# A threshold search with one dependent instruction per step, a bracket from segment maxima, and a second staging tile

## The chip, the cores and the metric

The kernel runs on all 8 cores of one Trainium2 chip. The time is the device time of the slowest core, in microseconds (us); smaller is better. The cores don't talk to each other: each computes its own eight blocks of 128 prompt tokens and one of the eight sample tokens.

## The reference, cut to what matters

One decoder layer with two mixers. The part that the change is about is the selection of keys in mixer A: every query has an index score for each key, keys later than the query are excluded, and softmax attention runs over the 256 keys with the highest score.

```
s = einsum('bthd,bsd->bths', q_idx, k_idx) * (IDX_DIM ** -0.5)
score = einsum('bths,bth->bts', relu(s), w_idx)
score = where(admissible, score, -inf)
_, idx = top_k(score, 256)
# attention of 8 heads (2 kv heads) over the gathered keys
```

Around it: RMSNorm and one wide input projection (queries, keys, values, index queries, gates g_a and g_b, and so on), a gated MLP branch with a spatial mix over 128 positions, two output projections merged by sigmoid gates, an output projection, a residual and a final RMSNorm.

## The kernel before

Each core has one program per engine, written out by hand; the order of the code is the order of each engine's queue, and semaphores (class `Signal`: `up` at the producer, `at` at the waiter) join them. The stages follow each other: norms and keys and values of all 4096 tokens, then the query projections together with the sample token's own selection, then the search and attention stage, then the MLP branch, the two output projections and the final norm. The change lies in the search and attention stage, about 440 to 1066 us of the profile.

**Blocks.** `OWN` = 8 blocks of 128 queries, i = 0 to 7; block i sees 512(i+1) keys in i+1 groups of 512. For a block, PE computes index scores per group in 8 pairs of matmuls (`idx_scores`, L916), ACT applies ReLU (`relu`, L1320), and PE sums the heads with their weights into PSUM bank 4 (`idx_sum`, L932). ACT copies the bank to `accs[i % 2]` (`score_copy`, L1373) once a group is done. PE sums at j = 1 of the next group only when that copy is done (`score_act`).

**The search.** DVE looks for the threshold between the 256th and 257th score of each query (a query is a partition) by bisection. `setup` takes the maximum and minimum of all scores, adds the penalty `pen` (1e6 for keys after the query) in the last group for the minimum and subtracts it for the maximum, and `bracket` makes of them a lower bound `lo0`, the width `w0`, the widths `HK` halved 1 to 17 times and the first threshold `TC[0]`. Each of the 16 steps (`iterate`) is a count and two small instructions, each waiting for the one before:

```
cnt = sum(acc >= TC[k])                      # L1805, whole row, with its accumulator read
tmpc = (cnt >= 255.5) * HK[k]                # L1808
TC[k+1] = (tmpc - HK[k+1]) + TC[k]           # L1810
```

`mask` (L1816, L1820) writes 0 or -1 for every key into `negm`, and PE adds it times 30000 to the attention scores (L1048), so that unselected keys vanish in the softmax. Attention of block i: PE computes scores of a tile of 128 keys and 4 heads (L1047, L1048), ACT takes the exponential (`exps`, L1338), PE multiplies by the values (`att_pv`, L1064); 4(i+1) tiles for each of two head groups g. The first group accumulates in banks 5 and 6, the second in banks 7 and 4. DVE divides by the sums (`normalise`, L1827 and L1832), PE transposes (`att_out`, L1072) and DVE copies to `oaT` (`out_copy`, L1838).

**The order.** PE: index scores of block i+1, then attention of block i, and so on. For blocks 3 to 6 (`ahead`) the first two score tiles of attention i go ahead of the last `idx_sum` of block i+1, and ACT's copy of that last group stands behind the first exponential. The transposes of the second head group of block i are in the third pair of block i+2's index scores. DVE: mask of block i, setup of block i+1, then `before_norm[i][g]` steps of block i+1 ahead of each normalisation (1+2, 1+1, 1+2, 2+2, 2+3, 2+3, 3+3), the copies, and all remaining steps.

**Filling work.** While ACT is busy with ReLUs, PE works at 24 units f of projections that are needed later (`fill_step` L967, `fill_unit` L876). Units 0 to 15 are gate columns: ACT takes the tanh in three column parts (`third_out`, L1349) into the one staging tile `stgf`, and SP writes the parts to the DRAM tensor `spill_g` (L512), from where the last stages read them. Each part waits until the same part of the unit before has left (`out_sp`). Unit 0 is spread over block 1's index scores. Units 1 and 2 (`early_unit` = 1, `EARLY` = 2) run in one piece between the index scores of block 1 and the attention of block 0; that attention begins when unit 2 is emptied, as it needs its banks. Pool loads the weights.

Of the kernel before, what the change touches and what calls it, by code (L numbers as in the profile page):

```python
# [6 lines left out]
F32 = mybir.dt.float32  # L7
# [13 lines left out]
OWN = 8  # L21
# [3 lines left out]
NIT = 16  # L25
TOPK = 256
# [35 lines left out]
def emit(nc, table):  # L62
# [77 lines left out]
    pow2 = small(o, 128, F32); o += 128  # L140
# [132 lines left out]
    stgf = buf(160.5, 4 * (TOK + 1), F32)  # L273
    stg = [buf(160.5 + i * 2, 2 * KB) for i in range(2)]
# [4 lines left out]
    HK = bs[:, 0:NIT + 1]  # L279
    TC = bs[:, 32:32 + NIT + 2]  # L280
    cnt = bs[:, 64:65]
    tmpc = bs[:, 65:66]
    rmax = bs[:, 66:67]
    rmin = bs[:, 67:68]
    rmin2 = bs[:, 68:69]
    rmax2 = bs[:, 71:72]
    lo0 = bs[:, 69:70]
# [20 lines left out]
    gB = buf(176.625, 4 * (TOK + 1), F32)  # L308
    junkv = buf(178.5, 2 * KB)
# [52 lines left out]
    score_act = sig("score_act")  # L362
    self_dve = sig("self_dve")
# [86 lines left out]

    def unit_banks(f):
# [31 lines left out]
    def sp_program(sp):  # L483
# [25 lines left out]
        for f in range(16):  # L509
            for t in range(3):  # L510
                sp.wait_ge(fill_act.sem, fill_act.at((f, t)))
                sp.dma_start(out=spill_g[f][:, SPL[t]:SPL[t + 1]], in_=stgf[:, SPL[t]:SPL[t + 1]]).then_inc(out_sp[t].sem, out_sp[t].up(f))  # L512
# [38 lines left out]
    def pool_program(pool):  # L551
# [12 lines left out]
        for k in range(NIT + 1):  # L564
            pool.memset(pow2[:, k:k + 1], float(2.0 ** -(k + 1)))
        pool.memset(epsc[:, 0:1], 1e-6)
# [144 lines left out]
    def pe_program(pe):  # L711
# [207 lines left out]
        def idx_sum(i, kg, j):  # L919
# [4 lines left out]
            if j == 1 and gn >= 1:  # L924
                pe.wait_ge(score_act.sem, score_act.at(gn - 1))
# [125 lines left out]
        def att_pv(i, g, kb):  # L1051
# [175 lines left out]
    def act_program(act):  # L1227
# [94 lines left out]
        def exps(i):  # L1322
# [3 lines left out]
            for t in attn_tiles(i):  # L1326
# [40 lines left out]
        def score_copy(i, kg):  # L1367
# [5 lines left out]
            act.copy(out=accs[i % 2][:, kg * 512:(kg + 1) * 512], in_=ps[4][:, 0:512]).then_inc(score_act.sem, score_act.up(gn))  # L1373

        def idx_block(i):
# [13 lines left out]
            if not (i >= 1 and ahead(i - 1)):  # L1389
                score_copy(i, i)  # L1390
# [91 lines left out]
    def dve_program(dve):  # L1482
# [24 lines left out]
        def key_penalty():  # L1507
# [3 lines left out]
            for par in range(2):  # L1511
                ins = dve.tensor_scalar(out=pen[:, par * 512:(par + 1) * 512], in0=kposb[:, par * 512:(par + 1) * 512], scalar1=qrel[:, par:par + 1],
                                        scalar2=CBIG, op0=ALU.is_gt, op1=ALU.mult)
# [249 lines left out]
        def bracket():  # L1763
# [3 lines left out]
            v = done(dve.tensor_scalar(out=w0, in0=w0, scalar1=float(2.0 ** -10), scalar2=1e-3, op0=ALU.mult, op1=ALU.add))  # L1767
# [394 lines left out]
```

## Time and profile before

| | us |
|---|---|
| median of 3 runs | 1593.94 |
| the fastest of them | 1593.45 |
| the profiled execution, device time | 1592.17 |
| its slowest core (core 6), first to last instruction | 1591.1 |
| its fastest core (core 1) | 1579.9 |

All durations and moments in this document come from the profiled execution, on its slowest core; moments count from the span's start. The 1.1 us between span and device time lie around the program. PE is TensorE's matmuls, PEld its weight loads, DVE VectorE, ACT ScalarE, POOL GpSimd and SP SyncE. An idle time is given in brackets in the timeline, with the instruction whose end released the engine.

### The profile page before, as it was taken

Reading aid. Unit: us, or ns where it says so; the run is one execution under the profiler, and the core shown is the slowest. Engines: PE = TensorE matmul, PEld = TensorE weight load, DVE = VectorE, ACT = ScalarE, POOL = GpSimd, SP = SyncE. Lnnn points to the kernel's source line nnn. Section 1 sums busy time; section 2 is a strip of 40 time slices with the busy share of each in tenths; the row PEclk is TensorE's granted clock in tenths of the full one; section 3 lists DMA queues with packets and bytes.
Section 4 is the critical chain, followed back from the end, with each engine's and each line's share of the span. In section 5 each row is a group of like instructions: output and inputs, shape, how many; then the busy total and the mean of one; then the engine's idle time right before and its main releaser. Section 6 shows DMA issues by size and latency. Waiting matters only on the chain.

```text
span 1591.1 us, 30187 instructions; the slowest of 8 cores (1579.9 to 1591.1 us)
## 1 busy us (share of the span) xinstructions
PE 1494.7 (94%) x10866; PEld 857.0 (54%) x10866; DVE 869.6 (55%) x1543; ACT 752.0 (47%) x1234; POOL 158.3 (10%) x315
## 2 busy tenths in 40 slices
PE   4999989999997979999999999999999999999997
PEld 2666656666643434435344356664666666666443
DVE  3887730015775788889878889626310222332334
ACT  3766622210166779799899993474221100000212
POOL 1232231100010000000000000101000111110000
PEclk9999999999999989999999999999999999999999
DMA  8898736743243211111120213931344888884542
GB/s 187 270 270 249 216 69 95 117 75 59 38 73 62 45 27 27 28 31 25 32 50 6 54 23 64 166 105 27 66 72 76 128 150 154 151 146 82 185 152 113
DMA packets 46369, 157.73 MB, mean 99 GB/s; under 512 B 6393, under 2 KB 13068, under 8 KB 39951
## 3 DMA queue, kind: packets, MB, share of 16 engines
q0 software_dynamic: 28032, 89.68, 32.9%
q1 hardware_dynamic: 18194, 66.13, 13.4%
q8 instruction: 92, 1.51, 0.4%
q14 instruction: 51, 0.42, 0.1%
HBM read 197.17 MB, written 29.38 MB: 142 GB/s over the span
## 4 chain that ended last, share of the span: by engine, by line
PE 80%; DVE 8%; DMA 4%; issue 3%; ACT 3%; POOL 0%; DVEq 0%; ACTq 0%; SPq 0%; POOLq 0%
PE psall L876 36%; PE psall L744 7%; PE psall L916 6%; DVE arena L1805 5%; PE psall L1204 5%; PE psall L1064 4%; PE psall L967 4%; PE psall L1047 4%; PE psall L1048 4%; PE psall L1122 3%; PE psall L932 2%; PE psall L716 2%; PE psall L745 2%; DMA arena<-wkvki 2%; ACT arena L1320 1%
## 5 line engine op out<-in xcount | busy, mean ns | idle before, releaser
L876 PE MATMUL psall<-arena 128*128 128x352 bf16 x3984 | 607.8, 309 | 4.7 <-DVE arena L1578 1.7
L876 PEld LDWEIGHTS psall<-arena 128*128 128x128 bf16 x3984 | 380.4, 98 | 188.2 <-issue 5.8
L1805 DVE TENSOR_SCALAR_CACHE_REDUCE arena<-arena 128x512 uint8<-128x512 f32 (+7 forms) x128 | 334.3, 2611 | 14.6 <-DVE arena L1810 0.5
L1320 ACT ACTIVATE arena<-psall 128x1024 bf16<-128x1024 f32 x288 | 282.3, 1033 | 23.6 <-PE psall L916 20.3
L916 PE MATMUL psall<-arena 128*128 128x512 bf16 x576 | 172.9, 384 | 17.5 <-ACT arena L1320 14.2
L1338 ACT ACTIVATE arena<-psall 128x512 bf16<-128x512 f32 x288 | 170.4, 597 | 39.3 <-PE psall L1048 22.5
L744 PE MATMUL psall<-arena 128*128 128x512 bf16 x512 | 145.3, 384 | 10.6 <-ACT arena L1258 7.2
L967 PE MATMUL psall<-arena 128*128 128x352 bf16 (+1 forms) x672 | 140.9, 312 | 0.0
L1064 PEld LDWEIGHTS psall<-arena 128*128 128x128 bf16 x1152 | 87.8, 98 | 74.9 <-issue 13.4
L1047 PE MATMUL psall<-arena 128*128 128x512 bf16 x288 | 113.4, 394 | 11.9 <-ACT arena L1349 7.1
L1064 PE MATMUL psall<-arena 128*128 128x129 bf16 x1152 | 113.3, 221 | 2.6 <-ACT arena L1338 1.6
L745 PE MATMUL psall<-arena 128*128 128x128 bf16 x512 | 113.0, 221 | 0.0
L1048 PE MATMUL psall<-arena 128*128 128x512 bf16 x288 | 112.2, 389 | 0.0
L1204 PE MATMUL psall<-arena 128*128 128x512 bf16 x512 | 110.9, 379 | 0.0
L1448 ACT ACTIVATE arena<-psall 128x352 f32<-128x352 f32 (+1 forms) x48 | 18.4, 456 | 193.1 <-PE psall L876 193.0
L1962 DVE TENSOR_TENSOR arena<-psall,arena 128x352 f32<-128x352 f32 (+1 forms) x48 | 21.7, 507 | 147.6 <-PE psall L876 147.6
L967 PEld LDWEIGHTS psall<-arena 128*128 128x128 bf16 x672 | 55.6, 98 | 66.0 <-issue 29.9
L744 PEld LDWEIGHTS psall<-arena 128*128 128x128 bf16 x512 | 50.5, 99 | 73.8 <-issue 18.6
L916 PEld LDWEIGHTS psall<-arena 128*128 128x128 bf16 x576 | 46.3, 97 | 74.0 <-issue 57.6
L1204 PEld LDWEIGHTS psall<-arena 128*128 128x128 bf16 x512 | 50.0, 98 | 60.5 <-issue 0.8
L1491 DVE SCALAR_TENSOR_TENSOR arena<-arena 128x2048 bf16<-128x2048 f32 (+1 forms) x33 | 77.6, 2351 | 5.5 <-DVE arena L1487 5.2
L639 POOL DMA_DIRECT2D arena<-wfm x24 | 13.1, 546 | 560.8 <-PE psall L967 435.4
(290 smaller groups left out, 1425.3 us busy)
## 6 DMA issues: line engine op xcount, KB each, us to landing
arena<-x_all SPq DMA_DIRECT2D x40, 1024.0 KB, 8.2
arena<-wfm POOLq DMA_DIRECT2D x80, 512.0 KB, 6.4
arena<-spill_g SPq DMA_DIRECT2D x16, 512.5 KB, 8.9
arena<-wout POOLq DMA_DIRECT2D x16, 512.0 KB, 9.1
y_own<-arena POOLq DMA_DIRECT2D x8, 1024.0 KB, 4.2
spill_g<-arena SPq DMA_DIRECT2D x32, 176.0 KB, 3.8
knew<-arena POOLq DMA_DIRECT2D x32, 128.0 KB, 6.1
vnew<-arena POOLq DMA_DIRECT2D x32, 128.0 KB, 6.7
```

What stands on the lines that cost most here:

```text
L744: pe.matmul(ps[bKV][:, 0:512], lhsT=htb3[:, c, :], rhs=Wk3[:, c, 0:512], start=(c == 0), stop=(c == 15))
L745: ins = pe.matmul(ps[bKI][:, 0:128], lhsT=htb3[:, c, :], rhs=Wk3[:, c, 512:640], start=(c == 0), stop=(c == 15))
L876: ins = pe.matmul(ps[banks[t]][:, 0:SPL[t + 1] - SPL[t]], lhsT=w_c, rhs=src_c[:, SPL[t]:SPL[t + 1]], start=first, stop=last)
L916: ins = pe.matmul(ps[pa + u][:, 0:512], lhsT=qiT[:, t8 * 128:(t8 + 1) * 128], rhs=kiT_all[:, cols], start=True, stop=True)
L967: ins = pe.matmul(ps[unit_banks(f)[t]][:, 0:SPL[t + 1] - SPL[t]], lhsT=w3[:, c, :], rhs=hT3[:, c, SPL[t]:SPL[t + 1]], start=(c == 0), stop ...
L1047: pe.matmul(ps[bk][:, 0:512], lhsT=kT3[:, g, kb * 128:(kb + 1) * 128], rhs=qT3[:, 4 * g:4 * g + 4, tok], start=True, stop=False)
L1048: pe.matmul(ps[bk][:, 0:512], lhsT=negm[:, kb * 128:(kb + 1) * 128], rhs=identB4, start=False, stop=True).then_inc(att_pe.sem, att_pe.up(( ...
L1064: ins = pe.matmul(acc, lhsT=pt[:, u * 128:(u + 1) * 128], rhs=v4[:, kb, g, 0:129], start=(kb == 0 and u % 2 == 0), stop=(kb == nkb - 1), s ...
L1204: ins = pe.matmul(ps[banks[gi]][0:nparts, 0:512], lhsT=lhs_fn(c), rhs=v3(wo[gi][c // 4], 4)[:, c % 4, :], start=(c == 0), stop=(c == 15))
L1320: act.activation(out=Rb[n % 4], in_=psall[:, pa * 512:(pa + 2) * 512], func=AF.Relu).then_inc(idx_act.sem, idx_act.up(n))
L1338: act.activation(out=PT[n % 3], in_=ps[sbank(i, n - anum[(i, 0, 0)])][:, 0:512], func=AF.Exp, scale=SCALE).then_inc(att_act.sem, att_act.u ...
L1805: v = done(dve.tensor_scalar(out=jnk3[:, 0:span], in0=accs[i % 2][:, 0:span], scalar1=TC[:, k:k + 1], scalar2=None, op0=ALU.is_ge, op1=ALU ...
```

## The change

The search works on scores scaled by `UNIT` = 2^-40, so that thresholds are tiny beside any count. A step becomes:

```
nxt = [+h, -h] + TC[k]                       # 128x2, waits for nothing in the step
cnt = sum(acc >= TC[k]) - 255.5
TC[k+1] = max(min(cnt, nxt[0]), nxt[1])      # the only instruction behind the count
```

The steps' halves ± h are prepared per block in `STEP` from the constants `halving`. `bracket` has four instructions, three of them waited for, where it had six. The lower bound of the search for blocks 1 to 7 is the smallest of 256 segment maxima over the earlier groups (256 disjoint segments, so at least 256 scores reach it), and no longer the row's minimum, so one pass over the earlier groups goes. The last group of a block is no longer copied by ACT: DVE reads bank 4 itself and applies the penalty in the same instruction (signal `score_dve`), and PE waits for that before it writes the bank again, in `idx_sum` of the next block and in `att_pv` of the second head group. ACT's other score copies become activations with a scale. The second early unit (f = 2) has a staging tile of its own, `stge`, and its tanh no longer waits for the transfers of unit 1.

```diff
@@ pe_program, idx_sum
             if j == 1 and gn >= 1:
-                pe.wait_ge(score_act.sem, score_act.at(gn - 1))
+                if kg == 0:
+                    pe.wait_ge(score_dve.sem, score_dve.at(i - 1))
+                else:
+                    pe.wait_ge(score_act.sem, score_act.at(gn - 1))
@@ att_pv
+            if kb == 0 and g == 1 and i + 1 < OWN:
+                pe.wait_ge(score_dve.sem, score_dve.at(i + 1))
@@ act_program, exps
-                if t[1:] == (0, 0) and ahead(i):
-                    score_copy(i + 1, i + 1)
@@ third_out
-            if f >= 1:
+            if f >= 1 and f != early_unit + 1:
                 act.wait_ge(out_sp[t].sem, out_sp[t].at(f - 1))
-            act.activation(out=stgf[:, SPL[t]:SPL[t + 1]], in_=ps[unit_banks(f)[t]][:, 0:SPL[t + 1] - SPL[t]], func=AF.Tanh, scale=0.5).then_inc(
+            act.activation(out=unit_stage(f)[:, SPL[t]:SPL[t + 1]], in_=ps[unit_banks(f)[t]][:, 0:SPL[t + 1] - SPL[t]], func=AF.Tanh, scale=0.5).then_inc(
@@ act_program, idx_block
-            if not (i >= 1 and ahead(i - 1)):
-                score_copy(i, i)
@@ dve_program, bracket
-            v = done(dve.tensor_scalar(out=w0, in0=w0, scalar1=float(2.0 ** -10), scalar2=1e-3, op0=ALU.mult, op1=ALU.add))
-            dve.wait_ge(self_dve.sem, v)
-            v = done(dve.tensor_tensor(out=lo0, in0=rmin, in1=w0, op=ALU.subtract))
-            dve.wait_ge(self_dve.sem, v)
-            v = done(dve.tensor_tensor(out=w0, in0=rmax, in1=lo0, op=ALU.subtract))
-            dve.wait_ge(self_dve.sem, v)
-            v = done(dve.tensor_scalar(out=HK, in0=pow2[:, 0:NIT + 1], scalar1=w0, scalar2=None, op0=ALU.mult))
-            dve.wait_ge(self_dve.sem, v)
-            v = done(dve.tensor_tensor(out=TC[:, 0:1], in0=lo0, in1=HK[:, 0:1], op=ALU.add))
+            v = done(dve.tensor_scalar(out=w0, in0=w0, scalar1=float(1.0 + 2.0 ** -10), scalar2=1e-3 * UNIT, op0=ALU.mult, op1=ALU.add))
+            dve.wait_ge(self_dve.sem, v)
+            done(dve.tensor_scalar(out=bs[:, 0:2 * NIT], in0=halving.rearrange("p k s -> p (k s)"), scalar1=w0, scalar2=None, op0=ALU.mult))
+            v = done(dve.scalar_tensor_tensor(out=TC[:, 0:1], in0=w0, scalar=-0.5, in1=rmax, op0=ALU.mult, op1=ALU.add))
@@ setup, i > 0
-                dve.tensor_reduce(out=rmax2, in_=ac[:, 0:i * 512], axis=AX.X, op=ALU.max)
-                v = done(dve.tensor_reduce(out=rmin2, in_=ac[:, 0:i * 512], axis=AX.X, op=ALU.min))
+                v = done(dve.tensor_reduce(out=smax, in_=v3(ac[:, 0:i * 512], 256), axis=AX.X, op=ALU.max))
                 dve.wait_ge(self_dve.sem, v)
-            dve.wait_ge(score_act.sem, score_act.at(gnum[(i, i)]))
-            v = done(dve.tensor_tensor(out=ac[:, last], in0=ac[:, last], in1=pn, op=ALU.add))
-            dve.wait_ge(self_dve.sem, v)
-            v = done(dve.tensor_reduce(out=rmin, in_=ac[:, last], axis=AX.X, op=ALU.min))
-            dve.wait_ge(self_dve.sem, v)
-            v = done(dve.scalar_tensor_tensor(out=ac[:, last], in0=pn, scalar=-2.0, in1=ac[:, last], op0=ALU.mult, op1=ALU.add))
-            dve.wait_ge(self_dve.sem, v)
+                dve.tensor_reduce(out=rmin, in_=smax, axis=AX.X, op=ALU.min)
+                dve.tensor_reduce(out=rmax2, in_=smax, axis=AX.X, op=ALU.max)
+            dve.wait_ge(idx_pe.sem, idx_pe.at(("acc", 8 * gnum[(i, i)] + 7)))
+            ins = dve.scalar_tensor_tensor(out=ac[:, last], in0=ps[4][:, 0:512], scalar=UNIT, in1=pn, op0=ALU.mult,
+                                           op1=ALU.subtract if i > 0 else ALU.add)
+            ins.then_inc(score_dve.sem, score_dve.up(i))
...
@@ iterate
-            v = done(dve.tensor_scalar(out=jnk3[:, 0:span], in0=accs[i % 2][:, 0:span], scalar1=TC[:, k:k + 1], scalar2=None,
+            done(dve.tensor_scalar(out=nxt, in0=STEP[:, k, :], scalar1=TC[:, k:k + 1], scalar2=None, op0=ALU.add))
+            v = done(dve.tensor_scalar(out=jnk3[:, 0:span], in0=accs[i % 2][:, 0:span], scalar1=TC[:, k:k + 1], scalar2=0.5 - TOPK,
                                        op0=ALU.is_ge, op1=ALU.add, accum_out=cnt))
             dve.wait_ge(self_dve.sem, v)
-            v = done(dve.scalar_tensor_tensor(out=tmpc, in0=cnt, scalar=TOPK - 0.5, in1=HK[:, k:k + 1], op0=ALU.is_ge, op1=ALU.mult))
-            dve.wait_ge(self_dve.sem, v)
-            v = done(dve.scalar_tensor_tensor(out=TC[:, k + 1:k + 2], in0=tmpc, scalar=HK[:, k + 1:k + 2], in1=TC[:, k:k + 1],
-                                              op0=ALU.subtract, op1=ALU.add))
+            v = done(dve.tensor_scalar(out=TC[:, k + 1:k + 2], in0=cnt, scalar1=nxt[:, 0:1], scalar2=nxt[:, 1:2], op0=ALU.min, op1=ALU.max))
```

## Rows read from the trace of the kernel before

**Rows 1.** The page: the span of the slowest core.
```profile
span 1591.1 us, 30187 instructions; the slowest of 8 cores (1579.9 to 1591.1 us)
PE 1494.7 (94%) x10866; PEld 857.0 (54%) x10866; DVE 869.6 (55%) x1543; ACT 752.0 (47%) x1234; POOL 158.3 (10%) x315
```

**Rows 2.** Who waited for whom: us in total, times, longest.
```profile
PE psall L916 <- ACT arena L1320: 14.2, 29, 1.4
...
PE psall L1026 <- DVE arena L1820: 8.4, 1, 8.4
PE psall L1047 <- ACT arena L1349: 7.1, 1, 7.1
...
PE psall L1047 <- DVE arena L1820: 3.3, 1, 3.3
PE psall L1014 <- DVE arena L1820: 2.5, 1, 2.5
...
PE psall L932 <- DVE arena L1832: 1.7, 1, 1.7
...
ACT arena L1349 <- DMA spill_g<-arena: 12.9, 3, 10.3
```

**Rows 3.** Timeline around the early units: start, us, engine, line [idle before].
```profile
473.53 7.21 PE L876 MATMUL psall<-arena 128*128 128x352 bf16 x48 [1.38 <-ACT arena L1349]
...
487.82 0.58 PE L1047 MATMUL psall<-arena 128*128 128x512 bf16 x1 [7.08 <-ACT arena L1349]
```

**Rows 4.** Timeline of DVE, the first remaining step of block 3's search.
```profile
610.09 0.42 DVE L1838 COPY arena<-psall 128x512 bf16<-128x512 bf16 x1 [2.54 <-PE psall L1072]
610.43 2.33 DVE L1805 TENSOR_SCALAR_CACHE_REDUCE arena<-arena 128x2048 uint8<-128x2048 f32 x1
612.70 0.08 DVE L1805 DVE_READ_ACCUMULATOR arena<-arena 128x1 f32 x1
612.88 0.16 DVE L1808 SCALAR_TENSOR_TENSOR arena<-arena 128x1 f32<-128x1 f32 x1
613.16 0.22 DVE L1810 SCALAR_TENSOR_TENSOR arena<-arena 128x1 f32<-128x1 f32 x1
613.50 2.35 DVE L1805 TENSOR_SCALAR_CACHE_REDUCE arena<-arena 128x2048 uint8<-128x2048 f32 x1
```

**Rows 5.** Timeline of DVE in setup of block 3: neighbours without a wait.
```profile
592.88 0.16 DVE L1798 TENSOR_TENSOR arena<-arena 128x1 f32<-128x1 f32 x1
592.96 0.15 DVE L1799 TENSOR_TENSOR arena<-arena 128x1 f32<-128x1 f32 x1
```

**Rows 6.** Groups of DVE instructions by form: busy us, mean ns, idle before.
```profile
L1628 DVE TENSOR_REDUCE arena<-arena 128x32 f32<-128x512 f32 x4 | 2.7, 686 | 0.4
...
L1662 DVE TENSOR_SCALAR arena<-arena 128x3 f32<-128x3 f32 x8 | 1.8, 226 | 0.6
```

**Rows 7.** Timelines of ACT, PE and DVE around the attention of block 4.
```profile
730.28 0.59 ACT L1373 COPY arena<-psall 128x512 f32<-128x512 f32 x1
...
743.40 0.39 PE L1064 MATMUL psall<-arena 128*128 128x129 bf16 x4
...
746.91 0.24 DVE L1827 RECIPROCAL arena<-psall 128x2 f32<-128x2 f32 x2 [0.17 <-PE psall L1048]
...
760.47 0.24 DVE L1827 RECIPROCAL arena<-psall 128x2 f32<-128x2 f32 x2 [0.17 <-DVE arena L1810]
...
761.78 0.62 PE L932 MATMUL psall<-arena 128*32 128x512 bf16 x4 [1.74 <-DVE arena L1832]
...
768.53 0.40 PE L932 MATMUL psall<-arena 128*32 128x512 bf16 x4
...
770.58 0.40 PE L932 MATMUL psall<-arena 128*32 128x512 bf16 x4
```

**Rows 8.** Stretches behind two of the waits: busy us per engine, PEclk, DMA.
```profile
487.00:492.00 5.00, 4.18 (x18) 1.98 (x19) 0.00 (x0) 2.58 (x6) 0.00 (x0) 0.58 0.74 145
532.00:536.00 4.00, 4.00 (x21) 2.04 (x20) 3.41 (x7) 2.45 (x5) 0.00 (x0) 0.57 0.73 103
```

More of the change, by code:

```diff
@@ L139, in emit @@
     pen = small(o, 4096, F32); o += 4096
-    pow2 = small(o, 128, F32); o += 128
+    pow2 = small(o, 64, F32); o += 64
+    halving = small(o, 8 * NIT, F32).rearrange("p (k s) -> p k s", s=2); o += 8 * NIT
     qrel = small(o, 8, F32); o += 32
@@ L511, in sp_program @@
                 sp.wait_ge(fill_act.sem, fill_act.at((f, t)))
-                sp.dma_start(out=spill_g[f][:, SPL[t]:SPL[t + 1]], in_=stgf[:, SPL[t]:SPL[t + 1]]).then_inc(out_sp[t].sem, out_sp[t].up(f))
+                sp.dma_start(out=spill_g[f][:, SPL[t]:SPL[t + 1]], in_=unit_stage(f)[:, SPL[t]:SPL[t + 1]]).then_inc(out_sp[t].sem, out_sp[t].up(f))
         for f in range(16, 24):
@@ L563, in pool_program @@
         pool.iota(iota_i, pattern=[[1, 16]], base=0, channel_multiplier=0).then_inc(const_pool.sem, const_pool.up("iota"))
-        for k in range(NIT + 1):
+        for k in range(16):
             pool.memset(pow2[:, k:k + 1], float(2.0 ** -(k + 1)))
+        for k in range(NIT):
+            pool.memset(halving[:, k, 0:1], float(2.0 ** -(k + 2)))
+            pool.memset(halving[:, k, 1:2], -float(2.0 ** -(k + 2)))
         pool.memset(epsc[:, 0:1], 1e-6)
@@ L1372, in score_copy @@
                 act.wait_ge(mask_dve.sem, mask_dve.at(i - 2))
-            act.copy(out=accs[i % 2][:, kg * 512:(kg + 1) * 512], in_=ps[4][:, 0:512]).then_inc(score_act.sem, score_act.up(gn))
+            act.activation(out=accs[i % 2][:, kg * 512:(kg + 1) * 512], in_=ps[4][:, 0:512], func=AF.Copy, scale=UNIT).then_inc(
+                score_act.sem, score_act.up(gn))
         def idx_block(i):
@@ L1784, in setup @@
                 dve.wait_ge(score_act.sem, score_act.at(gnum[(i, i - 1)]))
[L1785 to L1786 removed]
+                v = done(dve.tensor_reduce(out=smax, in_=v3(ac[:, 0:i * 512], 256), axis=AX.X, op=ALU.max))
                 dve.wait_ge(self_dve.sem, v)
[L1788 to L1794 removed]
+                dve.tensor_reduce(out=rmin, in_=smax, axis=AX.X, op=ALU.min)
[4 more added lines that the diff above has]
+            ins.then_inc(score_dve.sem, score_dve.up(i))
+            dve.wait_ge(score_dve.sem, score_dve.at(i))
+            if i == 0:
+                v = done(dve.tensor_reduce(out=rmin, in_=ac[:, last], axis=AX.X, op=ALU.min))
+                dve.wait_ge(self_dve.sem, v)
+                v = done(dve.scalar_tensor_tensor(out=ac[:, last], in0=pn, scalar=-2.0, in1=ac[:, last], op0=ALU.mult, op1=ALU.add))
+                dve.wait_ge(self_dve.sem, v)
             v = done(dve.tensor_reduce(out=rmax, in_=ac[:, last], axis=AX.X, op=ALU.max))
@@ L1797, in setup @@
             if i > 0:
-                dve.tensor_tensor(out=rmin, in0=rmin, in1=rmin2, op=ALU.min)
                 v = done(dve.tensor_tensor(out=rmax, in0=rmax, in1=rmax2, op=ALU.max))
@@ L1815, in mask @@
             span = 512 * (i + 1)
-            v = done(dve.tensor_tensor(out=thr[:, i:i + 1], in0=TC[:, NIT:NIT + 1], in1=HK[:, NIT:NIT + 1], op=ALU.subtract))
+            v = done(dve.tensor_tensor(out=thr[:, i:i + 1], in0=TC[:, NIT:NIT + 1], in1=STEP[:, NIT - 1, 1:2], op=ALU.add))
             dve.wait_ge(self_dve.sem, v)
```

16 lines of the change are left out of this document (10 added, 6 removed).

## The prediction

> **What bounds the kernel now.** I read the page first: TensorE (PE) is busy 94% of the 1591.1 us span [rows 1], so an edit to the search on VectorE (DVE) is worth only what PE waits for it. The second view is therefore PE's list of waits [rows 2]. In the search stage (about 440 to 1066 us) it has three waits for a mask (L1820): 2.5 us before the attention of block 1 (L1014), 8.4 us before that of block 2 (L1026), 3.3 us before that of block 3 (L1047). One wait of 7.1 us is for ScalarE (ACT) at L1349, the tanh that empties an early projection unit into the staging tile. One of 1.7 us is for a normalisation (L1832). That is 23.0 us in all. The largest entry, 14.2 us in 29 pieces for the ReLU (L1320), is ACT's own pace and is touched only by a removed copy. The timelines say what each wait hangs on, and the windows what the clock does behind it.
>
> **What a search step costs.** In block 3's search a count starts at 610.43 and the next at 613.50, 3.07 us [rows 4]. The accumulator read ends at 612.78, so 0.72 us go to the two small dependent instructions L1808 and L1810 with their gaps: 0.10 + 0.16 + 0.12 + 0.22 + 0.12. The change puts one dependent instruction there, with two per-partition scalars, and one independent 128x2 instruction ahead of the count. A small instruction with no such scalar takes 0.16 (L1808), with one 0.22 to 0.23 (L1810, L1662) [rows 4, 6]; none with two is in the trace, and I take one more increment, 0.26 (bounds: 0.22, the second is free, and 0.34). The independent one takes 0.23 like L1662, but L1799, which waits for nothing, starts 0.08 after the 0.16 us L1798: two neighbours overlap by 0.08 [rows 5]. So it costs 0.15 (bounds 0.08 and 0.34, its whole length plus a gap). New overhead: 0.10 + 0.26 + 0.12 + 0.15 = 0.63. **A step saves 0.09 us**; the bounds give 0.20 saved (0.52) and 0.18 lost (0.90); the independent one dear alone gives 0.10 lost. The count's own length I hold unchanged: same elements, same form, one more immediate.
>
> The row shows two neighbours without a wait 0.08 us apart. The Trainium skill ("VectorE: DVE Perf Modes", section "The DRAIN you can't avoid") says that chaining instructions without semaphores saves nothing, because the next does not start until the pipe is empty. By that, the prepared thresholds would cost a full slot of 0.34 us and a step would become 0.10 us longer, its dear bound above; the 0.08 us of L1799 speak against it.
>
> **Where the steps lie.** Before each normalisation DVE runs a fixed number of steps of the next block (`before_norm`, unchanged), and after them it waits in `out_copy` for PE's transposes, 2.54 us in block 2 (610.09) [rows 4]. From there the remaining steps run, 13, 14 and 13 for blocks 1, 2 and 3, and end in the mask. So whatever `setup` saves ahead of that point is swallowed by this wait, and the mask of these blocks comes earlier, against PE, only by the remaining steps: 13 x 0.09 = 1.2, 14 x 0.09 = 1.3, 13 x 0.09 = 1.2 us. The waits of 2.5, 8.4 and 3.3 become 1.3, 7.1 and 2.1. Step saving on PE: **3.7 us** (with 0.20: 2.5 + 2.8 + 2.6 = 7.9; with 0.18 lost: -7.2). Later blocks have no mask wait, so their steps are worth nothing.
>
> **The second staging tile.** PE waits from 480.7 to 487.8 because the second early unit's tanh waits for the first one's three spill transfers to leave the one tile (12.9 us of ACT's wait in 3 pieces) [rows 2, 3]. With a tile of its own, the tanh can follow PE at once. What is left is ACT's own time; the same hand-over one unit earlier cost PE 1.38 us (473.53) [rows 3]. 7.1 - 1.4 = **5.7 us**. The mask of block 0 is no new wait: it precedes this point already, as L1820 is in no wait of that block. Behind the 7.1 us wait the granted clock is 0.58 for 5 us, that is largely the 1.2 GHz level, worth 0.42 x 5 = 2.1 us; the 48 matmuls behind the 1.38 us wait take 7.21 us, 0.15 each, which is full pace for 352 columns [rows 3, 8]. I count the **2.1 us** in full. After the wait for block 1's mask, which shrinks from 2.5 to 1.3 us, 0.43 x 4 = 1.7 us are lost likewise [rows 8]; I count half, **0.8 us**. At blocks 2 and 3 the remaining waits are over 2 us and I count nothing.
>
> **Setup.** For block 5: a min reduction over 2560 elements goes (1.15 ns each by the count's 2.35 us for 2048 [rows 4]: 2.9 us), and two 512-wide passes of 0.69 us and about three small dependent ones of 0.26 go; two 256-wide reductions come (under 0.69, about 0.42 each). The segmented reduction should cost what the plain one did: 512 elements into 32 results take 686 ns [rows 6]. Net about 4 us. It is worth something in one place only: at block 4 PE ends its first group with the matmuls of 743.40, DVE normalises at 746.91, three more steps follow, the second normalisation is at 760.47 and PE waits 1.74 us for it at 761.78 [rows 7]. With 4 us less ahead of it, the first normalisation moves to about 743.9, 3.0 earlier, and the second to 760.47 - 3.0 - 3 x 0.09 = 757.2, finished a good 1 us later, while PE needs it at 760.0. The wait goes (**1.7 us**), and with it the slow clock: L932 at 761.78 and 768.53 are 6.75 us apart for two intervals that take 2.05 each when warm (768.53 to 770.58) [rows 7], **2.6 us**. If the segmented reduction is dear, these 4.3 us stay.
>
> **ACT's copies.** The copy of the last score group (0.59 us, at 730.28 in the middle of block 4's first exponentials [rows 7]) moves to DVE, where the addition read the tile anyway. In blocks 3 to 6 I take half of each, 4 x 0.3, and once in full ahead of block 1's ReLUs: **1.8 us** (0 to 3).
>
> **New waits.** PE now waits for DVE's read of bank 4 at the second group of each attention and at L932 of the next block. What stands ahead of that read on DVE is the mask, the segment maxima and two short reductions: in block 4 some 4 us after the mask, while PE's first group runs for 20 tiles, to 743.40 [rows 7]. Cost zero. If the cover went, everything behind `att_pv` on PE would stand, one wait a block.
>
> **Sum.** 3.7 + 5.7 + 2.1 + 0.8 + 1.7 + 2.6 + 1.8 = **18.4 us**. The profiled execution took 1592.2 us, 1.8 below the median 1593.9; 1592.2 - 18.4 = 1573.8, on the median's scale **1575.5 us**, 1.2% faster. DVE is freed of much more (128 steps x 0.09 = 11.5 us, and seven min reductions over 512 x 28 elements in all, 16.5 us), most of it where nobody waits.
>
> **Rivals.** (1) Every wait goes and the clock with it: the 23.0 us of waits, 2.1 + 1.7 + 2.6 of clock as above, as much as 3.5 more behind blocks 2 and 3, and 3 of copies: 36 us, 1558. It needs the mask of block 2 8.4 us earlier, that is 0.6 us for each of 14 steps; the whole overhead of a step is 0.72, and one dependent instruction stays. Chance 0.07. (2) The independent instruction costs a full slot: steps 0.10 longer, 1575.5 + 3.7 + 4.0 + 0.8 = 1584. The 0.08 us of L1798 and L1799 speaks against [rows 5]; 0.13. It is the case that the page named above would have. (3) The spill wait only moves on: the third unit needs the first tile or its transfers still in flight, and the 5.7 + 2.1 us stay: 1583. For it: ACT waited up to 10.3 us for one of them; against: a whole attention lies between. 0.09. (4) **Slower**: the count with its offset runs longer. Without steps the gain is 14.7 us; 40 steps stand ahead of waiting masks, so from 0.37 us a step on the kernel is slower than now, and were the count at half its rate (1.07, 1.6, 2.1 us a step in blocks 1 to 3) the three masks alone cost 14 + 22 + 28 = 64 us: 1594 - 15 + 64 = 1643 or more, as later masks come late too. Nothing shows it, but no count with a second constant is in the trace. 0.04. (5) The change doesn't do what it says, as VectorE's new STT is dear or the segment maxima cost per segment: 4.3 us less, 1580, inside the main range; 0.05.
>
> **How the numbers follow.** Forecast 0.62. Its range: steps from 0.20 saved (4.2 us better, with 0.9 of clock) to 0.18 lost (as rival 2, 3 us more), copies 0 to 3, clock and block 4 in or out (6 us): 1567 to 1587, as not all of these fail together. Taking in rivals 2, 3 and 5 the range is 1562 to 1588. A difference of 2% (32 us) is about what this kernel's measurement can tell from none. Faster than that needs 1562 or less, rival 1 and a little: 0.08. Slower by 2%: rival 4, 0.04. Within: 0.88.
>
> **What would show it.** In the changed profile: steps of block 3 at 2.98 us; PE's wait for the mask of block 2 near 7 us, those of blocks 1 and 3 near 1.3 and 2; no spill wait of ACT, L1047's 7 us down to about 1.4; no L932 wait for L1832; the `out_copy` wait of DVE still 2 to 3 us, in full where setup saved. I am wrong if the mask waits vanish, if a step isn't shorter, or if the last exponentials or spill units wait anew.

## The result, and the profile after

The changed kernel takes 1576.06 us (median; 1575.91 to 1576.29) where the kernel before, run beside it, takes 1593.45. The ratio of the two is 0.9895, 95% interval 0.9873 to 0.9918: 17 us or 1.05% faster, the interval being 13 to 20 us. Now and then an execution of any kernel here falls into a slower state, in which the cores of one die show a lower granted clock; every time and ratio in this document leaves those executions out. The forecast was 1575.5. Its size held. Its terms held less well: the clock's was too small, above all behind the mask of block 3, and a loss at the very start was not in it at all.

The page of the changed kernel gives the span of its slowest core, core 5, which answers to [rows 1]. TensorE (PE) has its 10866 instructions as before. VectorE (DVE) has lost 21 us of work, while GpSimd (POOL) has 346 instructions where it had 315.

```profile
span 1574.8 us, 30010 instructions; the slowest of 8 cores (1568.5 to 1574.8 us)
...
PE 1487.8 (94%) x10866; PEld 855.5 (54%) x10866; DVE 848.1 (54%) x1513; ACT 747.1 (47%) x1226; POOL 158.2 (10%) x346
```

The cores' mean span fell from 1586.1 to 1571.5 us. To see where that lies I cut the span at two points: the first index matmul of the search stage (L916 before, L925 after) and the first matmul of the group that follows the stage (L1141, L1155). These are the lines' own views for PE of core 6, before:

```profile
L916 PE MATMUL psall<-arena x576: 376/377/634, 433.6 to 922.8; 128*128 128x512 bf16 x192
...
L1141 PE MATMUL psall<-arena x64: 272/273/283, 1064.7 to 1066.4; 128*32 128x256 bf16 x64
```

and after:

```profile
L925 PE MATMUL psall<-arena x538: 376/377/634, 437.7 to 905.4; 128*128 128x512 bf16 x180
...
L1155 PE MATMUL psall<-arena x64: 272/273/283, 1047.2 to 1048.8; 128*32 128x256 bf16 x64
```

("376/377/634" is the shortest, median and longest in ns; then come the first and the last start. That L925 has 538 instructions and not 576 is a gap in the trace: its 576 weight loads are all there.) On core 6 the stage took 631.1 us and now takes 609.5. It also **begins 4.1 us later**. Over the eight cores the stage went from 627.4 to 609.2 us in the mean, 18.2 less, and its start from 433.2 to 437.0, 3.8 more. Before, the cores' stages were spread from 622.3 to 631.5 us; after, from 607.3 to 609.9.

PE's list of waits on core 6 (us, times, longest) answers to [rows 2]:

```profile
PE psall L925 <- ACT arena L1334: 15.7, 32, 1.2
...
PE psall L1038 <- DVE arena L1827: 7.3, 1, 7.3
...
PE psall L753 <- DMA arena<-wkvki: 5.4, 3, 2.8
...
PE psall L1059 <- DVE arena L1827: 1.5, 1, 1.5
...
PE psall L1059 <- ACT arena L1361: 1.4, 1, 1.4
...
PE psall L1026 <- issue: 0.2, 1, 0.2
```

The mask waits (now L1827) are 7.3 us before block 2 and 1.5 before block 3. The one before block 1 is gone: 0.2 us of plain issue stand at L1026. PE's wait for the early unit's tanh (L1361, below called the spill wait) was 7.1 us and is 1.4, as at the unit before it. The wait of block 4's next group (L932, now L944) for the normalisation is in the list no more. The third row stood at 2.4 us before: PE's waits for the first weights.

### The profile page after: what moved, and what is told of

It reads as the page before. It is cut to its first block, busy times and chain, and to the rows that moved or that the text cites. A ratio compares the mean times of both kernels' runs of the same rounds, so it can differ in the third digit from the quotient of the medians.

```text
span 1574.8 us, 30010 instructions; the slowest of 8 cores (1568.5 to 1574.8 us)
## 1 busy us (share of the span) xinstructions
PE 1487.8 (94%) x10866; PEld 855.5 (54%) x10866; DVE 848.1 (54%) x1513; ACT 747.1 (47%) x1226; POOL 158.2 (10%) x346
## 4 chain that ended last, share of the span: by engine, by line
PE 85%; DVE 6%; ACT 3%; issue 3%; DMA 2%; POOL 0%; DVEq 0%; ACTq 0%; POOLq 0%
PE psall L885 36%; PE psall L753 7%; PE psall L1218 7%; PE psall L925 6%; PE psall L979 5%; PE psall L1078 4%; PE psall L1059 4%; PE psall L1060 4%; PE psall L1136 4%; DVE arena L1815 3%; PE psall L944 2%; PE psall L754 2%; PE psall L725 2%; DMA arena<-wkvki 1%; ACT arena L1334 1%
## 5 line engine op out<-in xcount | busy, mean ns | idle before, releaser
L925 PE MATMUL psall<-arena 128*128 128x512 bf16 x576 | 170.5, 380 | 18.4 <-ACT arena L1334 14.9
L1459 ACT ACTIVATE arena<-psall 128x352 f32<-128x352 f32 (+1 forms) x48 | 18.4, 456 | 193.1 <-PE psall L885 193.0
L925 PEld LDWEIGHTS psall<-arena 128*128 128x128 bf16 x576 | 45.8, 96 | 74.4 <-issue 58.7
```

Of the source, the lines that this page charges most:

```text
L925: ins = pe.matmul(ps[pa + u][:, 0:512], lhsT=qiT[:, t8 * 128:(t8 + 1) * 128], rhs=kiT_all[:, cols], start=True, stop=True)
```

## The experiments

Each ratio is against the kernel before in the same series of runs. "Stage" and "start" are the search stage's length and start as cut above, means over the cores. Two profiles of the changed kernel itself give a stage of 609.2 and 609.5 us.

**The staging tile alone** (kernel before, plus `stge`):

```diff
+    stge = buf(128.5, 4 * (TOK + 1), F32)
+    def unit_stage(f):
+        return stge if f == early_unit + 1 else stgf
-            if f >= 1:
+            if f >= 1 and f != early_unit + 1:
```

> The kernel before with the second staging tile alone. The prediction's term: TensorE's wait for L1349 falls from 5.3 to 7.1 us (by core) to 1.4, and 2.1 us of clock come back, so 6 to 8 us less: 1586 to 1588, ratio 0.995 to 0.996. Rival (the wait moves to the third unit): search stage unchanged, 1594.

1586.76 us, ratio 0.9955 (0.9939 to 0.9970). PE's waits on its slowest core:

```profile
PE psall L1030 <- DVE arena L1824: 8.4, 1, 8.4
...
PE psall L1051 <- DVE arena L1824: 3.3, 1, 3.3
...
PE psall L1018 <- DVE arena L1824: 2.5, 1, 2.5
```

The mask waits are those of before to the tenth, and the spill wait is 1.4 us on all eight cores. The tile acts alone: 0.45% or 7.2 us by the ratio (5 to 10). The mean over the cores gains less. In the profiled executions the stage is 624.2 us, 3.2 below the one before, and in all executions the cores' mean span falls from 1587.4 to 1582.7 us, by 4.7. The reason is that the spill wait of the kernel before differs from core to core: 6.0, 3.6, 5.1, 1.9, 2.8, 5.3, 7.1 and 6.8 us on cores 0 to 7, 4.8 in the mean (the expectation's 5.3 to 7.1 was too narrow). The cores with the three longest, 6, 7 and 0, were the three slowest of the chip. The tile takes this difference away, and so the slowest core, which sets the time, gains most.

**Everything but the tile** (changed kernel, both units in `stgf` again):

```diff
-        return stge if f == early_unit + 1 else stgf
+        return stgf
```

> The changed kernel with the staging tile taken back. If the parts add up: 1576 + 6 to 8 = 1582 to 1584, with the 5 to 7 us wait back and the waits for the masks of blocks 2 and 3 at 7.3 and 1.5 as in the changed kernel. Rival (the tile's gain needs the faster search, or the search's needs the tile): a difference under 3 us or over 11.

1582.29 us, ratio 0.9925 (0.9907 to 0.9943), 6.2 us above the changed kernel by the medians and 4.8 by the ratios; stage 615.3, 6.1 more. On its slowest core:

```profile
PE psall L1059 <- ACT arena L1361: 7.6, 1, 7.6
```

The wait is back, 7.6 us here and 2.7 to 6.3 on the other cores, and the masks' waits stay within 0.3 us of the changed kernel's. Within the intervals tile and search are independent, and what they bring adds up.

**The step with two dependent instructions** (all else as changed):

```diff
+            done(dve.tensor_scalar(out=HK, in0=pow2[:, 0:NIT], scalar1=w0, scalar2=None, op0=ALU.mult))
...
-            done(dve.tensor_scalar(out=nxt, in0=STEP[:, k, :], scalar1=TC[:, k:k + 1], scalar2=None, op0=ALU.add))
...
-            v = done(dve.tensor_scalar(out=TC[:, k + 1:k + 2], in0=cnt, scalar1=nxt[:, 0:1], scalar2=nxt[:, 1:2], op0=ALU.min, op1=ALU.max))
+            v = done(dve.scalar_tensor_tensor(out=tmpc, in0=cnt, scalar=0.0, in1=HK[:, k:k + 1], op0=ALU.is_ge, op1=ALU.mult))
+            dve.wait_ge(self_dve.sem, v)
+            v = done(dve.scalar_tensor_tensor(out=TC[:, k + 1:k + 2], in0=tmpc, scalar=STEP[:, k, 0:1], in1=TC[:, k:k + 1],
+                                              op0=ALU.subtract, op1=ALU.add))
```

> The changed kernel, but each step ends in the two dependent instructions of before (compare and multiply, subtract and add) in place of the min-max, and nothing is prepared ahead of the count; one more small instruction per block fills the halves. Theory: a step is 0.10 us longer, so the masks of blocks 1 to 3 come 1.3 to 1.4 us later: waits near 1, 8.7 and 2.8 instead of 0, 7.3 and 1.5, and some clock, so 4 to 6 us more: 1580 to 1582. Rival (the step is worth more than its length, as with 128 steps in all): 128 x 0.10 = 13 us more, 1589.

1583.39 us, ratio 0.9932 (0.9910 to 0.9953), 7.3 us above the changed kernel by the medians and 5.9 by the ratios, where 4 to 6 were expected; its three times lie between 1582 and 1589, so that they alone don't settle the size. Its waits, core 4:

```profile
PE psall L1039 <- DVE arena L1831: 8.3, 1, 8.3
...
PE psall L1060 <- DVE arena L1831: 2.8, 1, 2.8
PE psall L1027 <- DVE arena L1831: 2.4, 1, 2.4
```

These are 8.3, 2.8 and 2.4 us against 7.3, 1.5 and none, 4.7 us in sum. On cores 0 and 1 PE had one more wait for a ReLU, of 6.9 and 3.9 us, which this experiment does not explain; on the other six the stage is 8.1 us longer than the changed kernel's. What is missing to 8.1 shows in the windows of core 4 (busy us with the count of instructions for PE, weight loads, DVE, ACT and POOL, then PE's granted clock, DMA share and GB/s). First this experiment:

```profile
500.00:560.00 60.00, 55.72 (x372) 25.47 (x371) 46.34 (x106) 50.05 (x67) 2.19 (x3) 0.97 0.18 39
640.00:700.00 60.00, 54.85 (x388) 25.39 (x389) 48.51 (x73) 51.44 (x71) 0.54 (x1) 0.97 0.09 22
```

and the changed kernel, same core and stretches:

```profile
500.00:560.00 60.00, 57.67 (x391) 26.32 (x390) 48.77 (x111) 52.47 (x70) 2.20 (x3) 1.00 0.19 39
640.00:700.00 60.00, 56.13 (x406) 25.77 (x404) 51.06 (x75) 54.14 (x74) 1.38 (x2) 1.00 0.17 30
```

Behind the waits of 2.4 and 2.8 us the granted clock is below full again: 0.97 over 60 us is 1.8 us, twice, 3.6 in all. 4.7 + 3.6 = 8.3, of the 8.8 us by which core 4's stage is longer. **A wait can cost the clock behind it besides itself, at block 3 as well**, where the prediction had counted none. It need not: behind the 2.8 us at block 3 all eight cores show a lower clock, behind the 2.4 us at block 1 five of the seven that have this wait. Cores 2 and 5 show none there, and their stages are the least lengthened, by 6.7 and 5.8 us.

**One more reduction in every setup** (changed kernel; `i` from 1 to 7):

```diff
+                    dve.tensor_reduce(out=bs[:, 90:91], in_=ac[:, 0:i * 512], axis=AX.X, op=ALU.min)
```

> The changed kernel with one reduction more in every setup, over all earlier groups (the pass that the change took away; its result is unused): 0.7 to 3.9 us more on VectorE per block, 16 us in all. Theory A (what setup costs is swallowed by the waits that follow it, 7.6, 0.6 + 1.4 + 3.2, 4.2, 1.9 + 3.1, 2.6 us and so on): masks in the same places, no new wait of TensorE, time 1576 within 1 us. Rival B (setup lies on the path): up to 16 us more, 1592, with longer waits for the masks.

1575.34 us, ratio 0.9887 (0.9846 to 0.9928); stage 608.6. The wait for block 2's mask:

```profile
PE psall L1038 <- DVE arena L1829: 7.2, 1, 7.2
```

That for block 3's is 1.5 us as well. DVE's busy time goes from 848.1 to 863.3 us, 15 us of work come back, and nothing moves. DVE waits for PE in `out_copy` after each setup anyway (2.31, 3.18 and 3.14 us after those of blocks 1 to 3 in the changed kernel) and takes the work from there. One full reduction less in every setup, which is what the 256 segment maxima save, is worth nothing by itself.

**Two more reductions in block 5's setup only**:

```diff
+                if i == 5:
+                    for c in (90, 91):
+                        dve.tensor_reduce(out=bs[:, c:c + 1], in_=ac[:, 0:i * 512], axis=AX.X, op=ALU.min)
```

> The changed kernel with two reductions of 2560 elements more (5.6 us on VectorE) in the setup of block 5 alone. In the changed profile VectorE waits 2.55 us ahead of block 4's first normalisation, and the second one ends 1.6 us before TensorE needs it. Theory: 5.6 - 2.55 - 1.6 = 1.4 us of wait at the head sum come back, and with them the slow clock behind it, some 2.6 us: 4 us more, 1580, the search stage at 613 in place of 609.2. Rival (this wait had another cause): nothing changes.

1578.0 us, ratio 0.9904 (0.9875 to 0.9933), 1.9 above the changed kernel by the medians and 1.4 by the ratios, so that the time alone does not settle it; stage 611.7, 2.5 more. The wait of block 4's next group is back, 1.5 or 1.6 us on all eight cores; on the slowest:

```profile
PE psall L944 <- DVE arena L1842: 1.5, 1, 1.5
```

So this is the one place that was found where a shorter setup pays, and only from a second reduction on: with one put back (the experiment before) no wait came. The wait is the one foreseen, 1.4 against 1.5 measured. The cost in all is less than the 4 us foreseen, as the clock behind this wait fell on one core of the eight only, core 3:

```profile
747.00:751.00 4.00, 2.89 (x14) 1.26 (x14) 2.23 (x7) 1.75 (x2) 0.00 (x0) 0.70 0.02 4
```

In the kernel before, where the wait was 1.7 to 1.8 us, it fell on four. The remaining 1 us of the longer stage is not behind this wait; 0.7 us of it lies ahead of PE's first filling matmul, at the head of the stage.

**The 31 more memsets in the kernel before**. The stage starts later in every version that fills `halving` on POOL, at 435.8 to 437.0 us in the profiles, against 433.2 in the kernel before and with the tile alone. Here the kernel before does nothing but issue 31 more such memsets ahead of its first weight load:

```diff
+        for k in range(31):
+            pool.memset(sm[:, k:k + 1] if k < 24 else smx[:, k + 16:k + 17], 0.0)
```

> The kernel before with 31 more one-column memsets on Pool in the place of the change's constants, nothing else. Theory A (their number delays the first weight load and everything after): first load at 7 to 8 us in place of 3.0, search stage starts 3 to 4 us later (436.5 to 437), time 1597, ratio 1.002. Rival B (the start of the changed kernel is later for another reason): first load at 4.1 us, as the memsets' own time says, search start at 433.2, time 1594.

The first load goes out at 6.9 to 8.4 us on the eight cores, where the kernel before issues it at 3.0, and the search stage starts at 435.9 instead of 433.2. POOL's timeline on core 0 (start, us, engine, line, and idle before it):

```profile
2.88 1.08 POOL L567 MEMSET arena<- 128x1 f32 x31
...
3.96 0.09 POOL L570 MEMSET arena<- 128x1 f32 x1
7.56 2.84 POOL L572 DMA_DIRECT2D arena<-wkvki  x5 [3.51 <-issue]
```

The memsets take 1.08 us. The load behind them comes 4.6 later, as 3.51 us pass with POOL waiting for nothing that the profile shows. The time itself is inconclusive: 1594.57 us, ratio 1.0010 (0.9992 to 1.0028), while 1597 was expected. The stage after the late start was 626.1 long, 1.3 shorter than before: the spill wait is 3.6 us in the mean there, and 4.8 in the kernel before, so part of the start is made up there.

**The halving constants on DVE** (changed kernel without the 32 memsets), run twice:

```diff
-        for k in range(NIT):
-            pool.memset(halving[:, k, 0:1], float(2.0 ** -(k + 2)))
-            pool.memset(halving[:, k, 1:2], -float(2.0 ** -(k + 2)))
...
+            dve.wait_ge(const_pool.sem, const_pool.at("consts"))
+            dve.tensor_scalar(out=halving[:, :, 0], in0=pow2[:, 0:NIT], scalar1=0.5, scalar2=None, op0=ALU.mult)
+            dve.tensor_scalar(out=halving[:, :, 1], in0=pow2[:, 0:NIT], scalar1=-0.5, scalar2=None, op0=ALU.mult)
```

> The changed kernel, but the 32 memsets of the step constants on Pool are replaced by two instructions on VectorE later on. In the changed kernel's profile Pool issues its first weight load at 7.65 us instead of 2.98, after 1.1 us of memsets and 3.6 us of idle time, and the search stage starts at 437.1 us (mean of the cores) against 433.2. Theory A (the memsets delay everything): first load near 3 us, search stage starts 4 us earlier, time 1572, ratio 0.9865. Rival B (the start varies from run to run for another reason, the first rows come from elsewhere): first load earlier, but the search starts no earlier and the time stays at 1576.

1573.8 us, ratio 0.9875 (0.9858 to 0.9893). The profiled execution of this first run took 8491 us, so nothing is read from its trace. The second was run beside the changed kernel itself:

> The changed kernel with the step constants made by two instructions on VectorE, again, as its first profile can't be used for moments. Theory: first weight load at 3.0 us, search stage starts at 433 (3 us earlier than in the changed kernel), same length, 1573 to 1574. Rival: start and time as in the changed kernel.

> The changed kernel once more, as the reference of the two next runs on the same chip: 1576, ratio 0.989, search stage 609 us, starting at 436 to 437.

1573.71 us, ratio 0.9884 (0.9865 to 0.9904), and the changed kernel 1576.09, ratio 0.9900 (0.9881 to 0.9918). The intervals of the two ratios overlap, but the times themselves do not: 1573.65 to 1574.63 in five runs against 1575.10 to 1578.27 in six. The two POOL timelines, changed kernel first (core 5):

```profile
3.96 0.09 POOL L577 MEMSET arena<- 128x1 f32 x1
...
7.65 2.84 POOL L579 DMA_DIRECT2D arena<-wkvki  x5 [3.60 <-issue]
```

then the one with the constants on DVE:

```profile
2.92 0.09 POOL L574 MEMSET arena<- 128x1 f32 x1
2.96 4.47 POOL L576 DMA_DIRECT2D arena<-wkvki  x8
```

The load goes out at 2.96 again, right behind the memset. The stage starts at 434.1 instead of the 436.7 of the changed kernel beside it and is 610.8 long instead of 609.5: 2.6 us gained and 1.3 given back in the profiled executions. In the median of the times 2.4 us are gained, and 1.9 in the cores' mean span over all executions (1572.1 to 1570.2). **The memsets' late load costs about 2 us.**

**Three steps moved from behind the last output copy to ahead of it** (changed kernel):

```diff
-    before_norm = [(1, 2), (1, 1), (1, 2), (2, 2), (2, 3), (2, 3), (3, 3)]
+    before_norm = [(1, 2), (1, 2), (2, 2), (2, 2), (2, 3), (2, 3), (3, 3)]
+    between = (1,)
...
+            if i in between:
+                iterate_to(i + 1, k_of[i + 1] + 1)
```

> The changed kernel with the free time before the masks of blocks 2 and 3 used: one step more ahead of block 1's second normalisation, one between its two output copies, and one more ahead of block 2's first normalisation. Theory A (the masks hang on the steps left after the last output copy, not on the sum of VectorE's work): VectorE does the same work, and the mask of block 2 comes two steps earlier less 0.3 (4.6 us: the wait 7.3 becomes 2.7), that of block 3 one step (3.0 us: 1.5 becomes 0), with 1.5 to 4 us of clock: 1567 to 1569, ratio 0.984. Rival B (the sum of VectorE's work decides): no change, 1576.

1569.39 us, ratio 0.9844 (0.9803 to 0.9885); stage 603.8. PE's wait for block 2's mask on its slowest core:

```profile
PE psall L1039 <- DVE arena L1828: 2.9, 1, 2.9
```

and DVE's timeline, where one step now runs between block 1's two output copies:

```profile
542.06 0.41 DVE L1846 COPY arena<-psall 128x512 bf16<-128x512 bf16 x1
...
542.52 1.81 DVE L1816 TENSOR_SCALAR_CACHE_REDUCE arena<-arena 128x1536 uint8<-128x1536 f32 x1
...
544.89 0.42 DVE L1846 COPY arena<-psall 128x512 bf16<-128x512 bf16 x1 [0.17 <-DVE arena L1819]
```

The second copy finds the transposes done: what DVE waited there (3.18 us at this copy in the changed kernel, core 5) is now a step. The mask of block 2 comes 4.4 us earlier (7.3 to 2.9), that of block 3 is no wait any more. The total work of DVE is unchanged, 848.1 us. A mask's wait thus hangs on the steps that are left after the last output copy, which is the prediction's model of it.

**Both together**:

> The constants on VectorE and the retuned steps together. If they add up: search start at 433, search stage 604, 1576 - 6.5 - 2.5 = 1567, ratio 0.983. Rival (the earlier start is lost again, for instance to a weight load in the search stage): 1569.5.

**1566.93 us**, ratio 0.9842 (0.9822 to 0.9862), 1566.26 to 1567.91 in five runs. Start 434.0, stage 603.3. It is 9 us below the changed kernel beside it and 25 below the kernel before by the ratio, the fastest of all that ran.

## Why the forecast held, and where its steps did not

**The step** (0.09 us saved) held. This is DVE on core 6, behind the last output copy, and answers to [rows 4]:

```profile
602.63 0.42 DVE L1845 COPY arena<-psall 128x512 bf16<-128x512 bf16 x1 [3.14 <-PE psall L1086]
602.97 0.22 DVE L1814 TENSOR_SCALAR arena<-arena 128x2 f32<-128x2 f32 x1
603.09 2.34 DVE L1815 TENSOR_SCALAR_CACHE_REDUCE arena<-arena 128x2048 uint8<-128x2048 f32 x1
605.36 0.08 DVE L1815 DVE_READ_ACCUMULATOR arena<-arena 128x1 f32 x1
605.55 0.27 DVE L1818 TENSOR_SCALAR arena<-arena 128x1 f32<-128x1 f32 x1
605.93 0.23 DVE L1814 TENSOR_SCALAR arena<-arena 128x2 f32<-128x2 f32 x1
606.07 2.34 DVE L1815 TENSOR_SCALAR_CACHE_REDUCE arena<-arena 128x2048 uint8<-128x2048 f32 x1
```

Count to count is 606.07 - 603.09 = 2.98 us, the number forecast, against 3.07. (Over twelve steps on end the means are 2.98 and 3.08, so the saving is nearer 0.10.) The min-max with two per-partition scalars takes 0.27 (0.26 taken), the count with its offset 2.34 as before, and the prepared thresholds cost 606.07 - 605.93 = 0.14 us (0.15 taken) though they last 0.23. The wait of the copy ahead is still there, 3.14 us, where 2 to 3 were forecast.

That 0.14 also decides **rival 2**. The Trainium skill ("VectorE: DVE Perf Modes", section "The DRAIN you can't avoid") has it that a next instruction waits for the pipe to be empty even without a semaphore; the same section adds: "A next op that is not held starts earlier". The rows agree with the addition: the count, which waits for nothing, starts 0.09 us before the thresholds' instruction is over, and the dependent neighbours stand 0.11 us apart (605.44 to 605.55, 605.82 to 605.93). The prediction had priced an independent instruction by the first sentence at 0.34 us, and 0.14 is measured.

**The mask waits** held at block 2 and in kind: 1.3, 7.1 and 2.1 forecast, none, 7.3 and 1.5 measured. The experiment with two dependent instructions brings back 2.4, 8.3 and 2.8, and the moved steps remove what they should. But they fell by 5.4 us in sum where 3.7 were forecast, and at block 1 a good part of the surplus is no saved step. Two steps of that block are longer than the others in the kernel before, on all eight cores: 2.20 and 3.10 us from count to count instead of 2.01. On core 6 one small instruction of the second lasts 1.31 us instead of 0.22:

```profile
515.73 1.31 DVE L1810 SCALAR_TENSOR_TENSOR arena<-arena 128x1 f32<-128x1 f32 x1
```

In the changed kernel one step of the block takes 2.26 instead of 1.91 us, and seven cores have no other such step. So 0.9 of the 2.5 us come from there, and 1.3 from 13 steps of 0.10. The experiment with two dependent instructions says the same from the other side: one step of block 1 takes 3.3 us there on seven cores, and the wait is 2.4; on core 1 it takes 2.63, and the wait is 0.8. What holds DVE in these steps was not found, and the prediction had no term for it.

**The staging tile** held for the time, which the slowest core sets: 1.4 us left forecast, 1.4 measured; 5.7 + 2.1 = 7.8 us forecast, 7.2 by the tile alone and 4.8 to 6.2 by its removal. The 5.7 us are core 6's. Over the cores the wait falls by 3.4 us in the mean, from 4.8 to 1.4, which the prediction, read from one core, did not say. Rival 3 falls with it.

**The setup** held as a mechanism, and its clock was over-sized. What it frees on DVE is worth nothing but at block 4. There 1.7 + 2.6 = 4.3 us were forecast. The wait of 1.7 us is gone; putting two reductions back brought 1.5 us of it, with the slow clock on one core only. Segment maxima cost what a plain reduction does. These are a plain one of the kernel before and the segment maxima of the changed kernel, both over 1024 elements, on core 6:

```profile
530.22 1.21 DVE L1785 TENSOR_REDUCE arena<-arena 128x1 f32<-128x1024 f32 x1
524.25 1.21 DVE L1791 TENSOR_REDUCE arena<-arena 128x256 f32<-128x1024 f32 x1
```

Rival 5 falls, and of the **new waits** on PE for DVE's read of bank 4 none is in the list.

**The clock was mis-sized.** The step that failed is "at blocks 2 and 3 the remaining waits are over 2 us and I count nothing": it holds at block 2 and fails at block 3, where 1.5 us of wait are left. These are the stretches of the kernel before, core 6, with a granted clock that is not full; the last number but two is the clock:

```profile
441.00:457.00 16.00, 14.50 (x97) 5.99 (x94) 12.47 (x50) 12.78 (x16) 5.40 (x5) 0.79 0.41 51
481.00:497.00 16.00, 8.17 (x58) 4.49 (x59) 4.98 (x13) 6.51 (x13) 0.54 (x1) 0.79 0.59 98
529.00:537.00 8.00, 6.33 (x40) 3.48 (x41) 6.74 (x14) 3.42 (x6) 0.00 (x0) 0.79 0.65 88
577.00:593.00 16.00, 7.15 (x51) 3.85 (x49) 14.10 (x23) 5.16 (x10) 0.54 (x1) 0.68 0.36 43
649.00:665.00 16.00, 12.72 (x85) 6.64 (x84) 13.86 (x23) 9.34 (x17) 0.54 (x1) 0.79 0.35 44
761.00:769.00 8.00, 7.21 (x33) 2.80 (x34) 5.72 (x9) 3.49 (x5) 0.00 (x0) 0.58 0.01 3
```

And after:

```profile
445.00:453.00 8.00, 6.75 (x54) 2.82 (x51) 6.42 (x28) 6.47 (x9) 3.26 (x4) 0.79 0.08 10
470.00:530.00 60.00, 54.18 (x376) 29.27 (x381) 43.62 (x115) 37.77 (x55) 4.15 (x7) 1.00 0.49 94
...
573.00:589.00 16.00, 10.76 (x74) 6.33 (x76) 11.45 (x23) 6.74 (x12) 0.00 (x0) 0.68 0.15 27
600.00:720.00 120.00, 112.59 (x749) 48.53 (x761) 104.29 (x146) 112.10 (x144) 2.48 (x4) 1.00 0.15 33
```

The second number of a row is PE's busy time. Multiplied by what the clock lacks, it is 3.0 + 1.7 + 1.3 + 2.3 + 2.7 + 3.0 = 14 us before and 1.4 + 3.4 = 4.8 after. Taken in stretches of 1 us, so that idle time at a low clock counts for nothing, it is 13.8 and 4.1 us. The same sum for every core, by place, gives what the clock gave back:

| behind | forecast | core 6 | mean of the cores |
|---|---|---|---|
| the first index scores (441 to 457) | none | 1.4 | 1.6 |
| the spill wait | 2.1 | 1.7 | 1.3 |
| the wait for block 1's mask | 0.8 | 1.7 | 1.1 |
| the wait for block 2's mask | none | -1.0 | -0.4 |
| the wait for block 3's mask | none | 3.0 | 2.3 |
| the wait at block 4 | 2.6 | 3.0 | 1.5 |
| in all | 5.5 | 9.7 | 7.4 |

So block 3 was put at nothing and gave 2.3 to 3.0 us, since a wait of 3.3 us had the slow clock behind it on all eight cores and one of 1.5 us on none. The terms of the spill wait and of block 4 were too large for the mean core. That these errors nearly cancel is luck. The first row is not to be credited to the change either: two profiles of the changed kernel itself lose 1.9 and 3.1 us of clock there, in the mean of their cores, where the kernel before loses 3.4.

With this the stage's gain adds up. In the mean over the cores, PE's waits for masks fell by 5.4 us, the spill wait by 3.4 and the wait at block 4 by 1.8, 10.6 in sum; with 7.4 of clock that is 18.0, and the stage lost 18.2. On core 6 it is 5.4 + 5.7 + 1.7 = 12.8 of waits and 9.7 of clock, less 1.5 by which PE's waits for the ReLU grew: 21.0, where the stage lost 21.6.

**ACT's copies** (1.8 us, 0 to 3) were never tried alone. One place shows them at work. Ahead of block 1's ReLUs ACT loads a table, and in the kernel before the copy of block 0's scores stands in front of it; core 6:

```profile
443.69 0.59 ACT L1373 COPY arena<-psall 128x512 f32<-128x512 f32 x1 [1.58 <-PE psall L932]
...
446.85 1.93 PE L916 MATMUL psall<-arena 128*128 128x512 bf16 x4 [1.43 <-ACT arena L1320]
```

The table load starts 1.1 us behind the start of PE's last sum of block 0 there (444.30 against 443.18), and 1 us ahead of it without the copy (446.09 against 447.14). PE's 1.43 us of wait become three pieces of 0.33 to 0.47. From the stage's start to PE's first filling matmul the three kernels with the copy take 16.9, 16.9 and 17.3 us in the mean of the cores, and the nine without it 15.2 to 16.2. Between the means of the two groups lie 1.3 us, where the forecast had 0.6 for this place. The clock of the table's first row lies partly in the same stretch, and what belongs to which is not separated. For the copies inside the exponentials nothing is shown: PE's waits for the ReLU went from 14.7 to 14.4 us in the mean of the cores, and grew on core 6.

**The start was missed.** The prediction costed the constants nowhere. 31 more memsets stand in POOL's queue ahead of the first weight load, the load goes out 4.7 us later (7.65 against 2.96), and the stage starts 3.8 us later in the mean. The kernel with the constants on DVE measures it at about 2 us. PE's wait for the first weights shows where the time goes: in the mean of the cores it is 2.3 us in the kernel before, 4.7 with the 31 memsets put into it and 4.8 in the changed kernel. In the kernel with the 31 memsets core 6 alone waits no longer than before, 2.4 us, and it alone has no late start (431.9). The prediction counted what the change adds on DVE, ACT and PE, and never what it puts ahead of POOL's loads.

So the sum of 18.4 us came out at 17 because a larger gain in the stage (18.2 us in the mean and 21.6 on the core that had set the time, with more of it from the clock and from block 1 than forecast) paid for a loss at the start. The mechanisms were the forecast ones; that the total came so close is in part luck. Rivals 1 and 4 did not occur: the 7.3 us wait remains, and the count is not longer.

## What to carry to other kernels

Of an engine that is not the bound, look for the last point at which it waits for the bound itself: work that is saved ahead of that point is worth nothing (15 us put back changed no time here), while a tenth of a microsecond per step behind it counts, and moving three steps across it (6 to 7 us here) can be worth as much as making all of them cheaper. Price a wait of TensorE with the slow clock behind it, and look at every core for it, as it can be there on one and not on the next. Where the slowest core sets the time, ask too whether the wait that goes is as long on the others. And cost every statement of a diff, the constants in the preamble too, by what is issued behind it on the same queue.

## What the runs showed of the hardware beyond that

- The first load that POOL issues goes out at 6.9 to 8.4 us, with POOL idle for 2.9 to 4.4 us ahead of it, on all cores in the eight profiles with 64 small POOL instructions ahead of it; at 3.0 us and without a gap, on all cores, in the four with 32 or 33. What holds it was not found, and no number of instructions between these was tried.
- Small DVE instructions on 128x1: 0.16 us with no per-partition scalar, 0.22 with one, 0.27 with two. A dependent one starts 0.10 to 0.12 us after the end of the one it needs; an independent one of 0.22 to 0.23 us delays the next by 0.12 to 0.14.
- Whether the granted clock falls behind a short wait of PE differs from core to core in the same execution. It fell on all eight cores behind 3.3 us (block 3, kernel before) and 2.8 us (two dependent instructions), on five of eight behind 2.5 us (block 1, kernel before), on four of eight behind 1.7 to 1.8 us (block 4, kernel before), on one of eight behind 1.5 to 1.6 us (two reductions put back), and on none behind the 1.5 us of block 3 in the changed kernel. Where it fell, it took 1.5 to 3.1 us of PE's work.
